# The second half of the prompt is loaded behind the ada weights, and its normalisation is placed between the drains of the two halves

### What does this kernel compute?

```python
def rms_norm(x, g):
    xf = x.astype(jnp.float32)
    y = xf * lax.rsqrt(jnp.mean(xf * xf, axis=-1, keepdims=True) + EPS)
    return y.astype(x.dtype) * g

def modulate(x, g, shift, scale):
    return rms_norm(x, g) * (1 + scale[:, None, :]) + shift[:, None, :]

mod = jax.nn.silu(c) @ w_ada[l] + b_ada[l]
sh_m, sc_m, gt_m, sh_f, sc_f, gt_f = jnp.split(mod, N_MOD, axis=-1)
h = modulate(x, g_mix[l], sh_m, sc_m)
x = x + gt_m[:, None, :] * token_mixer(h, w_in[l], ...)   # z = h @ w_in, three mixers, @ w_out
h = modulate(x, g_ffn[l], sh_f, sc_f)
x = x + gt_f[:, None, :] * expert_choice_moe(h, ...)      # 16 experts
return rms_norm(x, g_final)
```

### Which lines change?

Before, the two loads of the prompt stood behind the fourth and the sixth of the eight `w_ada` transfers. After it, the second one stands behind all eight. On ScalarE the square sums of the second half move behind the drains of the first half; on VectorE its normalisation moves there too, and the splitting of the first four chunks of weights (`split_ahead([ring[0]])`) now stands, on both engines, between that and the drains of the second half. TensorE's program is not touched.

```diff
@@ sync: the loads
                 sp.dma_start(ada_w[:, j, 4 * h:4 * h + 4, :], src).then_inc(ada_in[n], 16)
-                if n in (3, 5):
-                    load_x(0, (n - 3) // 2)
+                if n == 3:
+                    load_x(0, 0)
+            load_x(0, 1)
             stream_until(ring[RS])
@@ scalar
-            for g in range(NG[0]):
-                x_stats(0, g)
+            x_stats(0, 0)
+            hT_drains(0, 0)
+            x_stats(0, 1)
             split_ahead([ring[0]])
-            for g in range(NG[0]):
-                hT_drains(0, g)
+            hT_drains(0, 1)
             mixers(0)
@@ vector
             for j in range(N_MIX):
-                if j >= 2:
-                    x_norm(0, j - 2)
+                if j == 2:
+                    x_norm(0, 0)
                 ada_drain(j)
                 if j:
                     mod_drain(j - 1)
@@ vector
             dve.wait_ge(gsm_ready, 2)
+            hT_drains(0, 0)
+            x_norm(0, 1)
             split_ahead([ring[0]])
-            for g in range(NG[0]):
-                hT_drains(0, g)
+            hT_drains(0, 1)
```

### Where does the old version spend its time?

How to read it: one execution, slowest core, us unless ns; L and a number is a source line. 1 busy time by engine, 2 the same in 40 slices (tenths; PEclk the granted TensorE clock), 3 DMA queues, 4 the chain that set the end, 5 groups by cost and what they waited for, 6 DMA issues and landing times.

```text
span 1678.3 us, 22407 instructions
## 1 busy us (share of the span) xinstructions
PE 1512.5 (90%) x8371; PEld 1305.1 (78%) x8371; DVE 1113.0 (66%) x1534; ACT 805.0 (48%) x1046; POOL 181.4 (11%) x168
## 2 busy tenths in 40 slices
PE   7699999879969988449999999999999999999980
PEld 1488888458638876249999999999999999999970
DVE  1544434637568986567677767776777677767754
ACT  3432233422242232336666666666666666666533
POOL 2011100000000000010121122102210211022000
PEclk9799999989979998779999999999999999999995
DMA  9234432343323207157788778877887788778818
GB/s 347 64 114 133 131 114 76 127 147 140 138 76 100 63 13 276 50 177 244 234 266 244 267 238 265 247 263 239 266 246 264 238 265 246 264 239 265 250 68 319
DMA packets 233220, 324.03 MB, mean 193 GB/s; under 512 B 9892, under 2 KB 193264, under 8 KB 233176
## 3 DMA queue, kind: packets, MB, share of 16 engines
q1 hardware_dynamic: 221784, 297.32, 53.3%
q0 software_dynamic: 9280, 25.47, 6.7%
q10 hardware_dynamic: 2112, 0.66, 0.2%
HBM read 291.90 MB, written 31.51 MB: 193 GB/s over the span
## 4 chain that ended last, share of the span: by engine, by line
PE 78%; DVE 13%; DMA 4%; ACT 2%; issue 1%; SPq 1%; POOL 0%; DVEq 0%; POOLq 0%; ACTq 0%
PE ps L1185 24%; PE ps L929 21%; PE ps L1183 10%; PE ps L1198 3%; PE ps L1206 3%; PE ps L1199 3%; PE ps L1207 3%; PE ps L1202 3%; PE ps L1089 1%; DVE idxu L1565 1%; PE ps L1188 1%; DVE aff L1566 1%; DVE vals L1563 1%; DMA gffn_b<-in_g_ffn 1%; DMA ada_w<-in_w_ada 1%
## 5 line engine op out<-in xcount | busy, mean ns | idle before, releaser
L1185 PE MATMUL ps<-xT,whi 128*128 128x384 f32 x2048 | 575.6, 356 | 1.3 <-DVE xT L1657 1.3
L1651 DVE TENSOR_TENSOR wlo<-raw,whi 128x2048 fp32r<-128x2048 f32 x192 | 437.3, 2292 | 191.8 <-ACT whi L857 191.8
L1183 PE MATMUL ps<-xT,wlo 128*128 128x192 f32 x1792 | 454.8, 254 | 0.0
L1185 PEld LDWEIGHTS ps<-xT,whi 128*128 128x128 f32 x2048 | 367.0, 188 | 2.2 <-issue 1.7
L857 ACT ACTIVATE whi<-raw 128x2048 fp32r<-128x2048 f32 x192 | 362.3, 1906 | 0.0
L1183 PEld LDWEIGHTS ps<-xT,wlo 128*128 128x128 f32 x1792 | 341.7, 191 | 0.0
L929 PE MATMUL ps<-hT,wring 128*128 128x512 f32 x1224 | 284.8, 392 | 8.0 <-DVE hT L1320 5.9
L929 PEld LDWEIGHTS ps<-hT,wring 128*128 128x128 f32 x1224 | 229.5, 189 | 56.7 <-issue 7.0
L929 PE MATMUL ps<-wo,Yhl 128*128 128x512 f32 x576 | 142.6, 411 | 15.8 <-DVE x L1495 10.9
L929 PEld LDWEIGHTS ps<-wo,Yhl 128*128 128x128 f32 x576 | 114.5, 200 | 43.1 <-issue 18.4
L874 ACT ACTIVATE gu_l<-ps 128x384 f32<-128x384 f32 x128 | 62.9, 491 | 157.3 <-PE ps L1185 157.3
(11 more groups left out here) (181 smaller groups left out, 1750.4 us busy)
## 6 DMA issues: line engine op xcount, KB each, us to landing
raw<-in_w_gate SPq DMA_DIRECT2D x64, 1024.0 KB, 5.0
raw<-in_w_up SPq DMA_DIRECT2D x64, 1024.0 KB
raw<-in_w_down SPq DMA_DIRECT2D x64, 1024.0 KB, 5.3
wraw<-in_w_in SPq DMA_DIRECT2D x34, 512.0 KB, 4.8
wraw<-in_w_ada SPq DMA_DIRECT2D x32, 512.0 KB, 4.8
ada_w<-in_w_ada SPq DMA_DIRECT2D x8, 1024.0 KB, 15.3
acc_d<-x SPq DMA_DIRECT2D x12, 512.0 KB, 2.7
h_d<-h SPq DMA_DIRECT2D x12, 512.0 KB, 3.9
```

The source lines that it names most:

```text
L1183: pe.matmul(out[:, 0:CAP], wlo[:, slot, w], xT[:, k, 0:CAP], start=False, stop=False, skip_group_check=True)
L1185: mm = pe.matmul(out[:, 0:2 * CAP], whi[:, slot, w], xT[:, k, :], start=k == 0, stop=k == KB - 1, skip_group_check=True)
L1651: dve.tensor_tensor(wlo[:, j % SPL, :], raw[:, j % RAW, :], whi[:, j % SPL, :].bitcast(F32), ALU.subtract).then_inc(w_split, 1)
```

### How long did it take before?

| | before |
|---|---|
| median of 3 runs | 1683.36 us (1683.26 to 1685.35) |
| profiled execution | 1680.07 us, span 1678.3 us |
| PE busy | 1512.5 us (90%) |
| DVE busy | 1113.0 us (66%) |
| ACT busy | 805.0 us (48%) |
| chain that ended last | PE 78%, DVE 13%, DMA 4%, ACT 2% |

### What was expected?

TensorE holds the chain almost alone from the mixers' start, so delay there lengthens the kernel: 1.4 us gained, then serial drains, squares, normalisation and split put mixers 6.8 us later. Predicted 1690.2 us, between 1687.0 and 1693.2.

### Did it help?

New time over old: 1.0037, so close to no change.

The changed kernel took 1689.09 us (median of 8 runs, 1685.90 to 1690.78) against 1683.28 us before (8 runs, 1679.31 to 1687.87). The ratio is 1.0037, with a 95% interval from 1.0025 to 1.0050: slower by about 6 us (5.8 us between the medians, 6.2 us by the ratio), clear of the noise.

The account below looks back on a forecast made before the run.

Parts of the forecast that it names:

- serial chain between scale and shift and the mixers: Behind scale and shift, before the mixers: drains, squares to normalised tiles, split and last drains run serially; mixers 6.8 us later.
- the second half's squares and normalisation: Between the two halves' drains: 8.11 us, formerly hidden, now in the path with some 0.7 us overlap, to about 61.0 us.
- The gain: Last ada product starts at about 35.65 instead of 37.09 us: 1.4 us gained, TensorE's first transposes still ahead of it.
- The split: Behind the normalisation: the 6.6 us wait from VectorE's first split to ScalarE's fourth comes afterwards, to 67.6 us.
- The sum: The chain's terms up to the mixers' start: mixers at about 77.5 us, 6.8 us later.
- the start of the drains: Scale and shift, which the first half's drains follow, ready at about 44.4 instead of 45.81 us.
- The first half's four pairs: Pairs of drains behind scale and shift: about 9.1 us, to 53.5 us.
- The 18.15 us of before: Eight pairs of drains before the change, from 52.41 to 70.56 us, some 2.27 us a pair.
- a second ramp: In the last four pairs of drains before the mixers: a little more than their 9.1 us.
- The way to the other side: Slack behind the mixers' start, or far more overlap of drains and squares: 1682 us; chances 0.04 faster, 0.06 the same.

### Why was the prediction right?

The prediction said 1690.2 us, slower, for a serial chain between scale and shift and the mixers; 1689.09 us was measured, and the mixers started 5.98 us later (76.63 instead of 70.65 us).

**The main cause is the program order: it puts the second half's squares and normalisation behind the first half's drains, on the way to the mixers.** They hold the chain from 52.42 to 60.52 us, 8.10 us; the prediction had taken 8.11 us for them from the kernel before (34.27 to 42.38 us), where they ran while ScalarE and VectorE waited for the ada product anyway. With the new order alone and the loads as before the mixers started 7.59 us later than before (ratio 1.0045, 1.0029 to 1.0061). With only the four squares moved back ahead of the first drains, 3.57 of the 5.98 us of delay came back; the square root and the normalisation still held the chain there for 3.31 us. No run moves the normalisation alone, so its own share rests on the chain. Within the 8.10 us the normalisation on VectorE is 2.74 us for four tiles of 128 by 1,024 float32; one of these operations takes 0.75 us (neighbours overlap a little), where a subtraction of two such tensors takes 1.22 us. The Trainium skill ("VectorE: DVE Perf Modes", section "Mode 2×_2P — use both read ports for one tensor") says that a float32 operation with a scalar gets twice the rate in SBUF and one with two tensors does not; the trace agrees in direction, with a factor of 1.6.

ScalarE could have done the squares earlier. In the timeline of the changed kernel its first drain waited 14.48 us for scale and shift:

```profile
44.14 0.78 ACT L702 ACTIVATE ht_a<-ps,modT,gsm 128x512 f32<-128x512 f32 x1 [14.48 <-DVE gsm L1613]
...
52.42 1.04 ACT L682 ACTIVATE xjunk<-xg 128x1024 f32<-128x1024 f32 x1
52.55 0.69 DVE L1321 TENSOR_TENSOR hT<-ht_d,hT 128x512 fp32r<-128x512 f32 x1
```

The second half was loaded within this wait. Its load was issued at 22.80 us, and the view of its tile gives the time from issue to landing of the prompt's two loads:

```profile
DMA to landing us min/median/max: 17.2/17.7/18.1
```

So it had landed by 40.9 us at the latest (taken alone, the second load has 17.2 us, which gives 40.0 us); in the run with the squares moved ahead the first of them starts at 39.87 us, released by the load. But the squares stand behind the drain in ScalarE's program, so they waited for scale and shift as well. The Trainium skill says in "Trainium Architecture — The Big Picture", section "Inside one NeuronCore", that each engine has its own instruction stream and that the engines synchronise only through semaphores. The trace agrees, and it shows what follows from it here: ScalarE stood idle for 14.48 us at one wait in its stream, ahead of work whose data landed inside that time.

**The gain was small, as forecast.** The first work behind scale and shift began 1.67 us earlier (44.14 instead of 45.81 us); the prediction said 1.4 us. The last ada weights no longer hold TensorE, but the product before it and the first transposes do: the transposes hold the chain up to 35.48 us, where the product starts. By the mixers' start, the later load is worth 1.6 us in the new order (76.63 us with it, 78.24 us without); in the old order it costs 3.27 us (73.92 us with it, 70.65 us without), because VectorE then normalises the late half before it drains the last ada product.

**The split is not the added cost.** The change puts the split of the first four chunks of weights behind the normalisation, where it holds the chain for 6.32 us (60.52 to 66.84); before, it held it for 6.60 us. Putting it back gains nothing: with the split ahead of both drains the mixers started at 78.22 us, 1.6 us later still, because the first transposes of the second half (1.98 us) no longer hide beside it; the first half's drains, which were 0.65 us shorter there, made up for a part.

**What was mis-sized.** The sum put the mixers 6.8 us later; it was 5.98 us. Two terms were each some 0.3 us too long: the start of the drains (44.4 us in the sum, 44.14 us measured), and the split, for which it took over the 6.6 us of before and which held the chain for 6.32 us. The rest, about 0.3 us, is rounding and small differences in the drains. The first half's four pairs took 9.10 us (44.14 us to the end of VectorE's last one at 53.24 us), of which the first square ran beside the last 0.82 us; the sum had 9.1 and 0.7 us. The second half's took 9.69 us (66.84 to 76.53 us), where the sum had about 9.9 us.

That the drains came out so close is in part luck. The 18.15 us of before, which the prediction halved, are not drains alone: VectorE's split of the fourth chunk is in them, as the chain of before shows.

```profile
52.44 1.23 DVE wring L1258
53.66 0.73 DVE ht_d L1314
```

Without that split, four pairs took 8.45 us, before (half of 16.90 us) and in the second half after the change (68.08 to 76.53 us). The first half's 9.10 us are these 8.45 us and 0.65 us of a start-up. In the second half what the prediction called a second ramp was that split of 1.23 us and no start-up.

The terms of the chain then close: −1.67 (scale and shift) + 8.10 (squares to normalised tiles) − 0.28 (split) − 0.18 (drains of both halves as they stand in the chain, 8.28 + 9.69 us against 18.15) = 5.97 us of the 5.98 us.

**The way to the other side did not happen.** The prediction named slack behind the mixers' start that takes up the delay, or far more overlap of drains and squares. There is no such slack: the chain from 76.63 us is TensorE alone for 123.39 us, and what comes behind the start took 1607.5 us, against 1607.7 us before. The overlap was 0.82 us.

### What carries over to other kernels?

Work that fills an engine's wait is free only while its place in the program is ahead of that wait: before moving it behind, add up what it will hold there. A load that is put later pays only as far as the next thing that holds the chain, here TensorE's own transposes (1.67 us), and it must not drag its consumers in front of a drain that others wait for. When something in the chain is moved, look also at what ran beside it unseen; here transposes of 1.98 us hid beside the split and came into the chain when it was put back.

### What did the runs show of the hardware that was not expected?

Put behind two more transfers of 1 MB, with the order on the engines as before, the 2 MB load of the second half released its first square 5.54 us later (39.81 instead of 34.27 us). If the 2.1 MB that now go ahead of it are all that made the difference, they moved at 379 GB/s, an estimate from these two times. It had been expected at about 37 us. That was read from the kernel before, where the last ada product starts at 37.09 us, as if all its weights had landed then. Two of its rows in the timeline, TensorE's loading of weights and the product, show that only the first of that product's two transfers had:

```profile
37.09 7.03 PE L937 MATMUL ps<-ada_w,silc 128*2 128x512 f32 x16 [1.47 <-DMA ada_w<-in_w_ada]
...
40.09 0.09 PEld L937 LDWEIGHTS ps<-ada_w,silc 128*2 128x2 f32 x1 [0.34 <-DMA ada_w<-in_w_ada]
```

The row at 40.09 us names a load as its releaser once more: the second transfer came in the middle of the product, in time, and so does not show as a wait; its idle time of 0.34 us is that of the neighbouring rows. The view of the tile of these weights gives the time of landing: the last two transfers were issued at 20.3 and 22.8 us and took 16.7 and 17.1 us, so they landed at 37.0 and 39.9 us. The end of the loads lay near 40 us before the change too.
